# RWKV norm items of the last six tiles: all in front of the output projection, or between its tiles

## The chip, the core and the metric

One core of a Trainium2 chip. The metric is device time of the whole program in microseconds (us). The engines are TensorE (PE in the rows, PEld its weight loads), VectorE (DVE), ScalarE (ACT), GpSimd (POOL) and SyncE (SP), which issues most transfers. Each engine runs its own list of instructions in the order in which they are written; what one needs from another it awaits on semaphores.

## What is computed

One layer of an encoder over 1536 tokens (1024 and 512), in fp32. A combined projection feeds two head groups. The RWKV group is a scan, the HGRN group a chunkwise recurrence in two directions. Both are normalized per head and gated, put side by side, and projected out; a second norm and a routed mixture of experts follow. What the change concerns, from the reference:

```python
y = ((y - mean) * lax.rsqrt(var + LNX_EPS)).reshape(B, T, D_RWKV)      # RWKV group, per head of 64
y = y * lnx_w + lnx_b + bonus * v                                      # shortened
y_a = y * g
o = o * lax.rsqrt(jnp.mean(o * o, axis=-1, keepdims=True) + HGRN_NORM_EPS) * gnorm_w   # HGRN group
y_b = o * jax.nn.silu(gate)
x = x + jnp.einsum('btc,cd->btd', jnp.concatenate([y_a, y_b], axis=-1), w_out[i])
h2 = _rms_norm(x, norm2_w[i])                                          # then routing and experts
```

## The kernel before

The program runs in stages: projection and RWKV scan, then `mix_hgrn_project_out` (from 1230 us), then the plan of the routing and the experts (from about 1700 us). The change is in the second of these.

That stage works on 12 tiles of 128 tokens. It contains three things.

- **The HGRN recurrence**, 12 steps `c`. Each step has `scores` (TensorE, many small products, then a mask on VectorE), `turn_k` (transposes of the keys, copied out by ScalarE), `grow` (the state product on TensorE, L2095, and the state update on VectorE, L2306), `out` (the step's output, L2105 and L2106) and `prep` (four multiplications on VectorE for a step two ahead, L2279 to L2289). A tile's HGRN output is complete when both directions have passed it, so tiles finish in the order 3, 4, 2, 5, 1, 6, 0, 7, 9, 10, 8, 11: two after each of steps 4, 5, 6, 7, 10 and 11. Tile numbers `n` below count in this order.
- **Norm items.** One RWKV item and one HGRN item per tile. An RWKV item: `r_sum` (GpSimd adds the two directions, L1930), `n_sq` (ScalarE squares, L2190), `n_ss` (VectorE reduces per head and scales, L2326 and L2329; ScalarE takes the root, L2199), `n_inv` (VectorE: reciprocal L2339 and scaling into `wide`, L2346), `n_wide` (TensorE transposes four blocks into the bank `ps_x`, L2121; ScalarE reads it back with weight and bias in four activations, L2211), `r_gate` (VectorE adds the bonus and multiplies the gate, L2351 and L2353). `r_next` issues the loads of later items on SyncE. An HGRN item: square (ScalarE, L2194), sums of squares by four small matmuls (L2113), root and reciprocal, factors spread into `wide` (ScalarE, L2204), transposes into `ps_x` (L2121), then two multiplications on VectorE (L2359, which reads `ps_x`, and L2363).
- **Output tiles.** Each multiplies a tile's 1024 normalized columns by `w_out` in two output halves (`half`, L2141). For the first six tiles the RWKV part is done ahead (`r_half`, L2130, "early halves", with `r_evict` on ScalarE and `r_add` of the residual on GpSimd). Then `x1` (VectorE, L2369 and L2370), its square and sum (ScalarE, L2226), `msq` and `h2n` (VectorE, L2379, L2384, L2386), two `turn`s (TensorE transposes of h2 into `ps_x`, L2150; ScalarE copies, L2235), `routed` (router product, L2157), and per two tiles the routing choice (`choose`, `weigh`, `rank`, `place`).

There is one bank `ps_x`. RWKV transposes, HGRN transposes and both turns of an output tile take it in program order; each must wait until the one before has been read.

What sets the order is `fillers` and `schedule`. `schedule` writes the recurrence step by step, and in four gaps of each step takes entries from the front of the list `fillers`, in order, until a budget is spent (2 up to step 4, 6 after it, counted by hand-written costs). An entry may carry the step that it needs. Every engine runs the same sequence, each its own part of it. In the kernel before, `fillers` first lists all 12 RWKV items with the early halves in between, then for each tile n its HGRN item n+1 and its output.

Of the kernel before, what the change touches and what calls it, by code (L numbers as in the profile page):

```python
# [15 lines left out]
ALU = mybir.AluOpType  # L16
# [3 lines left out]
P = 128  # L20
# [100 lines left out]
class Kernel:  # L121
# [1530 lines left out]
    def mix_hgrn_project_out(self):  # L1652
# [9 lines left out]
        UNITS = ITEMS + TILES  # L1662
        LAST_PAIR = TILES // 2 - 1
        RING_B, RING_G, RING_X = 2, 2, 3
        EARLY = 6
        with ExitStack() as ctx:
# [77 lines left out]
            is_r = lambda k: k < ITEMS  # L1744
# [16 lines left out]

            def summed(t):

                c = max(t, mirror(t))
                return bank_o.done(("o", c, int(t != c)))
# [7 lines left out]
            def fillers():  # L1773

                out = []
                for i in range(ITEMS + 5):
                    if 0 <= i - 6 < EARLY:
                        out.append(("r_evict", (i - 6, 0), 0, -1))
                    if 0 <= i - 7 < EARLY:
                        out.append(("r_add", (i - 7,), 0, -1))  # L1780
                    if 0 <= i - 8 < EARLY:
                        out.append(("r_load", (i - 8,), 0, -1))
                    if 0 <= i - 5 < EARLY:
                        out.append(("r_half", (i - 5, 1), 3.5, -1))
                    for name, k, cost in (("r_sum", i + 1, 0), ("n_inv", i - 2, 0), ("r_next", i, 1.0), ("n_sq", i, 0),
                                          ("n_ss", i - 1, 0.9), ("n_wide", i - 3, 1.1), ("r_gate", i - 4, 0)):
                        if 0 <= k < ITEMS:
                            out.append((name, (k,), cost, -1))
                    if 0 <= i - 5 < EARLY:
                        out.append(("r_evict", (i - 5, 1), 0, -1))  # L1790
                        out.append(("r_half", (i - 5, 0), 3.5, -1))
                ready = lambda n: max(FINISHED[n], mirror(FINISHED[n])) if n < TILES else 0

                def norm(name, n, cost=0.0):
                    if n < TILES:
                        out.append((name, (ITEMS + n,), cost, ready(n)))
# [5 lines left out]
                def route(name, n, *more):  # L1802
                    g = (n - 1) // 2 - 1
                    if n % 2 and 0 <= g < LAST_PAIR:
                        out.append((name, (g,) + more, 0.4 if name == "rank" else 0, 0))
                norm("n_sq", 0)
# [1053 lines left out]
```

How the kernel before makes its waits and increments, by code:

```python
    def waits(self, eng, *waits):  # L218
        for w in waits:
            if w is not None:
                eng.wait_ge(*w)
# [19 lines left out]
    def make_constants(self, pool, made):  # L241
        nc = self.nc
        nc.gpsimd.memset(self.ident[:], 0.0).then_inc(made, 1)
        nc.gpsimd.memset(self.headsum[:], 1.0).then_inc(made, 1)
        nc.gpsimd.memset(self.centre[:], -1.0 / RH).then_inc(made, 1)
        pool.wait_ge(made, 3)
        nc.gpsimd.affine_select(out=self.ident[:], in_=self.ident[:], compare_op=ALU.not_equal, fill=1.0,
                                base=0, pattern=[[-1, P]], channel_multiplier=1).then_inc(made, 1)
# [3 lines left out]
                                fill=0.0, base=-RH, pattern=[[0, RH]], channel_multiplier=1).then_inc(made, 1)  # L254
        nc.gpsimd.affine_select(out=self.centre[:, 0:RH], in_=self.centre[:, 0:RH], compare_op=ALU.is_gt,
                                fill=0.0, base=RH, pattern=[[0, RH]], channel_multiplier=-1).then_inc(made, 1)
        nc.gpsimd.affine_select(out=self.centre[:, RH:], in_=self.centre[:, RH:], compare_op=ALU.is_ge,
                                fill=0.0, base=-RH, pattern=[[0, RH]], channel_multiplier=1).then_inc(made, 1)
        pool.wait_ge(made, 8)
        nc.gpsimd.affine_select(out=self.centre[:], in_=self.centre[:], compare_op=ALU.not_equal, fill=1.0 - 1.0 / RH,
                                base=0, pattern=[[-1, P]], channel_multiplier=1).then_inc(made, 1)
```

## Time and profile before

| | us |
|---|---|
| median of three runs (2422.94 to 2430.99) | 2429.05 |
| the profiled execution: its own time | 2425.25 |
| span from first to last instruction in it | 2423.6 |
| TensorE busy in the span | 2266.9 (94%) |
| VectorE | 1028.8 (42%) |
| ScalarE | 719.3 (30%) |
| GpSimd | 418.3 (17%) |

The mean TensorE clock granted in that execution is 0.968 of full speed. The page cuts the span into 40 slices of 60.6 us; a digit is the busy share in tenths, and PEclk the granted clock in tenths. All numbers of the argument come from this one execution. In rows of the timeline the columns are the start in us, the duration, engine and line, operation, the tile written and the tiles read, shape and count, and in brackets how long the engine had been idle before and what ended that. An x8 of fp32 matmuls means four products in two passes each. Successive matmuls overlap a little, so the step from one group to the next is shorter than the duration printed.

### The profile page before, as it was taken

The numbers are of one execution on the slowest core, as the hardware profiler recorded it, in microseconds if no ns is written. First come the engines' busy times: TensorE is split into PE (matmuls) and PEld (weight loads), VectorE is DVE, ScalarE is ACT, GpSimd is POOL, SyncE is SP. The second block draws the span as 40 slices with busy tenths as digits, with TensorE's granted clock in tenths as the row PEclk, the third lists the DMA queues.
The fourth block names the chain that finished last, engine by engine and source line by source line (L and its number), as shares of the span: only waits on it lengthen the run. The fifth ranks groups of instructions, "written<-read, shape, count | busy, mean of one in ns | idle before, by whom it ended". The sixth has DMA issues, their size and how long they took to land. (4 is left out here: it accounts for less than half of the span.)

```text
span 2423.6 us, 64805 instructions
## 1 busy us (share of the span) xinstructions
PE 2266.9 (94%) x28110; PEld 1485.1 (61%) x28110; DVE 1028.8 (42%) x2175; ACT 719.3 (30%) x1446; POOL 418.3 (17%) x520
## 2 busy tenths in 40 slices
PE   7989999989999999999968888995899999999997
PEld 4444544445555555555556656753788888888883
DVE  3236777634745645645645645543111111111115
ACT  4224554534544534534512312221000000000003
POOL 1002222200000000000012100012433334333331
PEclk9999999999999999999969988997899999999999
DMA  4113343533342432432366733251899999999986
GB/s 137 35 49 130 133 153 122 190 71 90 90 125 65 117 99 69 121 95 68 109 193 179 214 111 102 92 184 48 325 360 358 332 360 332 357 331 357 363 308 227
DMA packets 359836, 436.48 MB, mean 180 GB/s; under 512 B 164896, under 2 KB 296112, under 8 KB 351408
## 3 DMA queue, kind: packets, MB, share of 16 engines
q1 hardware_dynamic: 343232, 397.94, 48.2%
q0 software_dynamic: 14256, 35.04, 5.9%
q8 instruction: 190, 3.11, 0.6%
q10 hardware_dynamic: 2112, 0.01, 0.1%
q14 instruction: 46, 0.38, 0.1%
HBM read 329.87 MB, written 102.93 MB: 179 GB/s over the span
## 5 line engine op out<-in xcount | busy, mean ns | idle before, releaser
L1161 PE MATMUL h_pp<-hT,r_wcol 128*128 128x512 f32 x832 | 414.1, 621 | 9.1 <-ACT h_iraw L1289 9.1
L2715 PE MATMUL e_ps_gu<-e_xT,e_wg 128*128 128x128 f32 x2048 | 236.6, 277 | 18.3 <-DVE e_xT L2790 18.3
L2715 PEld LDWEIGHTS e_ps_gu<-e_xT,e_wg 128*128 128x128 f32 x2048 | 233.8, 194 | 18.8 <-DVE e_xT L2790 18.8
L2715 PEld LDWEIGHTS e_ps_gu<-e_xT,e_wu 128*128 128x128 f32 x2048 | 233.7, 192 | 14.8 <-issue 14.8
L2715 PE MATMUL e_ps_gu<-e_xT,e_wu 128*128 128x128 f32 x2048 | 233.9, 275 | 0.0
L2724 PE MATMUL e_ps_y<-e_wd,e_hid 128*128 128x512 f32 x512 | 225.1, 593 | 1.1 <-DVE e_hid L2804 1.1
L1161 PEld LDWEIGHTS h_pp<-hT,r_wcol 128*128 128x128 f32 x832 | 142.1, 190 | 130.2 <-issue 109.2
L500 PE MATMUL h_pp<-hT,r_wcol 128*128 128x512 f32 x480 | 209.0, 593 | 1.3 <-DVE hT L770 1.3
L2797 DVE TENSOR_SCALAR e_y<-e_ps_y,e_row 128x512 f32<-128x512 f32 x32 | 24.0, 750 | 336.0 <-PE e_ps_y L2724 336.0
L2724 PEld LDWEIGHTS e_ps_y<-e_wd,e_hid 128*128 128x128 f32 x512 | 95.0, 191 | 108.3 <-issue 108.3
L500 PEld LDWEIGHTS h_pp<-hT,r_wcol 128*128 128x128 f32 x480 | 90.3, 190 | 109.7 <-issue 108.0
L2560 POOL DMA_INDIRECT e_x<-h,e_idx x140 | 136.4, 974 | 60.8 <-issue 30.8
L2763 ACT ACTIVATE e_silu<-e_ps_gu 128x512 f32<-128x512 f32 x32 | 19.1, 597 | 424.4 <-PE e_ps_gu L2715 424.3
L2141 PE MATMUL o_ps_out<-o_wout,y 128*128 128x512 f32 x288 | 140.1, 633 | 0.2 <-DVE y L2363 0.2
L1903 POOL MEMSET g_mask<- 128x256 f32 x1 | 0.3, 311 | 744.6 <-POOLq L1025 744.6
L1338 ACT ACTIVATE m_v<-m_ps_x 32x256 f32<-32x256 f32 x192 | 71.9, 374 | 145.1 <-PE m_ps_x L1220 143.4
L2804 DVE TENSOR_TENSOR e_hid<-e_ps_gu,e_silu 128x512 f32<-128x512 f32 x32 | 22.1, 692 | 211.1 <-PE e_ps_gu L2715 211.1
L752 POOL TENSOR_TENSOR r_spans<-r_spans 128x512 f32<-128x512 f32 x24 | 42.0, 1769 | 373.0 <-DVE r_spans L842 373.0
L500 PE MATMUL r_pp<-hT,r_wcol 128*128 128x512 f32 x240 | 105.4, 592 | 0.0
L2141 PEld LDWEIGHTS o_ps_out<-o_wout,y 128*128 128x128 f32 x288 | 56.3, 206 | 58.7 <-issue 58.7
L2759 ACT ACTIVATE e_y<-e_ps_y,e_row 128x512 f32<-128x512 f32 x32 | 22.0, 687 | 205.3 <-PE e_ps_y L2724 205.3
L500 PEld LDWEIGHTS r_pp<-hT,r_wcol 128*128 128x128 f32 x240 | 45.6, 190 | 56.9 <-issue 56.9
(374 smaller groups left out, 3456.8 us busy)
## 6 DMA issues: line engine op xcount, KB each, us to landing
e_wg<-in_moe_w_gate_dram SPq DMA_DIRECT2D x32, 2048.0 KB
e_wu<-in_moe_w_up_dram SPq DMA_DIRECT2D x32, 2048.0 KB, 14.6
e_wd<-in_moe_w_down_dram SPq DMA_DIRECT2D x32, 2048.0 KB
r_wcol<-in_w_in_dram SPq DMA_DIRECT2D x35, 512.0 KB, 5.3
ar<-r_ar SPq DMA_DIRECT2D x24, 512.0 KB, 2.7
kb<-r_kb SPq DMA_DIRECT2D x24, 512.0 KB, 2.8
m_ar<-ar SPq DMA_DIRECT2D x48, 256.0 KB, 4.7
m_kb<-kb SPq DMA_DIRECT2D x48, 256.0 KB, 3.5
```

The source lines that it names most:

```text
L500: last = nc.tensor.matmul(pp[k % SPANS][:], wcol[q][:, c], self.hT[:, c, s * SPAN:(s + 1) * SPAN], start=c == 0, stop=c == KT - 1)
L752: nc.gpsimd.tensor_tensor(gx[d][:], gi[d][:], sg[d][:], ALU.subtract).then_inc(*pool_aux.inc(f"gx{d}"))
L1161: last = nc.tensor.matmul(pp[n % 2][:], wcol[(k + 2) % 3][:, c], self.hT[:, c, span(s)], start=c == 0, stop=c == KT - 1)
L1338: last = nc.scalar.activation(out, ps_ru[quad[q]], ACT.Copy)
L2141: last = nc.tensor.matmul(ps_out[:, h * SPAN:(h + 1) * SPAN], y[:, k, tile(FINISHED[n])], wout[:, k, h * SPAN:(h + 1) * SPAN], start=k == ...
L2560: self.nc.gpsimd.indirect_dma_start(self.e_x[u][:, g], None, self.h2.rearrange("t (q e) -> (t q) e", q=4), bass.IndirectOffsetOnAxis(ap=se ...
L2715: last = nc.tensor.matmul(ps[:, q * P:(q + 1) * P], w[u][:, c, q * P:(q + 1) * P], xT[u][:, c * P:(c + 1) * P], start=c == 0, stop=c == KT ...
L2724: last = nc.tensor.matmul(ps_y[:, n * 512:(n + 1) * 512], hid[u][:, q * P:(q + 1) * P], wd[u][:, q, n * 512:(n + 1) * 512], start=q == 0, ...
L2759: return nc.scalar.activation(y[u][:, 0:512], ps_y[:, 0:512], ACT.Copy, scale=gate[u])
L2763: made = nc.scalar.activation(silu[:], ps_g, ACT.Silu)
L2797: return nc.vector.tensor_scalar(y[u][:, 512:], ps_y[:, 512:], gate[u], None, ALU.mult)
L2804: made = nc.vector.tensor_tensor(hid[u][:], ps_u, silu[:], ALU.mult)
```

## The change

Only the RWKV items of tiles 0 to 5, which have early halves, stay in front. The items of tiles 6 to 11 are taken apart and written between the steps of output tiles 0 to 5, one item per tile: in tile n the item 6 + n is scaled and transposed, and gated before the tile's second turn. In the new list `SEQ`, which numbers all norm items in one row, RWKV and HGRN items alternate from there on, so that each kind has one of the two buffers of `sq`, `var`, `wide`, `bv` and `gt`. The square of an HGRN item is written one tile earlier than before (n + 2 instead of n + 1). The loads tied to `r_next` of later items move to the first six: the second half of `w_out`, the first x tiles, the clearing of the routing slots and the small router weights.

```diff
-        UNITS = ITEMS + TILES
+        EARLY = 6
+        LEAD = EARLY
+        SEQ = [("r", k) for k in range(LEAD)] + [("h", 0)]
+        for n in range(1, TILES):
+            SEQ += [("r", LEAD + n - 1)] * (LEAD + n - 1 < ITEMS) + [("h", n)]
+        UNITS = len(SEQ)
...
-                for i in range(ITEMS + 5):
-                    if 0 <= i - 6 < EARLY:
-                        out.append(("r_evict", (i - 6, 0), 0, -1))
-                    if 0 <= i - 7 < EARLY:
-                        out.append(("r_add", (i - 7,), 0, -1))
-                    if 0 <= i - 8 < EARLY:
-                        out.append(("r_load", (i - 8,), 0, -1))
-                    if 0 <= i - 5 < EARLY:
-                        out.append(("r_half", (i - 5, 1), 3.5, -1))
-                    for name, k, cost in (("r_sum", i + 1, 0), ("n_inv", i - 2, 0), ("r_next", i, 1.0), ("n_sq", i, 0),
-                                          ("n_ss", i - 1, 0.9), ("n_wide", i - 3, 1.1), ("r_gate", i - 4, 0)):
-                        if 0 <= k < ITEMS:
-                            out.append((name, (k,), cost, -1))
-                    if 0 <= i - 5 < EARLY:
-                        out.append(("r_evict", (i - 5, 1), 0, -1))
-                        out.append(("r_half", (i - 5, 0), 3.5, -1))
...
+                def more(name, k, cost=0.0):
+                    if LEAD <= k < ITEMS:
+                        out.append((name, (at["r", k] if name[0] == "n" or name == "r_gate" else k,), cost, 0))
...
+                for i in range(LEAD + 5):
+                    early("r_evict", i - 6, 0, 0)
+                    early("r_add", i - 7, 0)
+                    early("r_load", i - 8, 0)
+                    early("r_half", i - 5, 3.5, 1)
+                    lead("r_sum", i + 1)
+                    lead("n_inv", i - 2)
+                    lead("r_next", i, 1.0)
+                    lead("n_sq", i)
+                    lead("n_ss", i - 1, 0.9)
+                    lead("n_wide", i - 3, 1.1)
+                    lead("r_gate", i - 4)
+                    early("r_evict", i - 5, 0, 1)
+                    early("r_half", i - 5, 3.5, 0)
...
                 norm("n_sq", 0)
                 norm("n_ss", 0, 0.9)
+                more("n_sq", LEAD)
                 norm("n_inv", 0)
+                more("n_ss", LEAD)
                 norm("n_wide", 0, 1.1)
+                norm("n_sq", 1)
                 for n in range(TILES + 1):
-                    norm("n_sq", n + 1)
+                    k = LEAD + n
+                    more("r_sum", k + 1)
+                    more("r_next", k)
+                    more("n_inv", k)
                     late("h2n", n - 1, 0)
...
                     norm("n_inv", n + 1)
                     late("half", n, 3.5, 0, 1)
+                    more("n_wide", k, 1.1)
+                    more("n_sq", k + 1)
                     norm("n_wide", n + 1, 1.1)
+                    norm("n_sq", n + 2)
                     route("choose", n, 1)
                     if n >= EARLY:
                         late("half", n, 3.5, 1, 0)
                     route("choose", n, 2)
                     if n < TILES - 1:
                         route("weigh", n)
+                    more("r_gate", k)
                     late("turn", n - 1, 1.1, 1)
                     late("half", n, 3.5, 1, 1)
+                    more("n_ss", k + 1)
                     late("x1", n, 0)
...
-                        elif k < PAIRS + RING_X:
-                            load_x(k - PAIRS)
-                        elif k == KY:
+                        if RING_X <= k < 2 * RING_X:
+                            load_x(k - RING_X)
+                        if PAIRS <= k + 2 < KY:
+                            load_wout(k + 2)
+                        if k == LEAD - 2:
...
-                        elif k == KY + 1:
+                        if k == LEAD - 1:
...
-                        if k >= ITEMS - PAIRS:
-                            load_wout(k - ITEMS + KY)
```

Left out are the waits and buffer indices that follow from the new numbering (`num(k)` in place of `k`), `g_full`, and a shortened `load_g`, which load the same tiles into the same buffers. In the new program all line numbers from here on are 29 to 32 higher.

How this stands on TensorE in output tile 1, from the sums for the next item (L2113) on. L2150 is the first turn of the tile before, L2141 an output half, L2121 HGRN transposes. Before:

```order
L2113 MATMUL o_ps_y<-allsum,o_sq 128x1 x4
L2150 MATMUL o_ps_x<-ident,o_x 128x128 x4
L2141 MATMUL o_ps_out<-o_wout,y 128x512 x4
L2121 MATMUL o_ps_x<-ident,o_wide 128x128 x4
L2073 MATMUL o_ps_s<-e_wg 32x32 x3
```

And now, from the end of that step's scores on (L2110). L2117 is the keys' turn, L2150 now the transposes of norm items, L2179 the second turn, L2170 an output half, L2134 the recurrence's out:

```order
L2110 MATMUL o_ps_s<-e_wg,e_wd 128x32 x8
L2117 MATMUL o_ps_k<-ident,e_wd 128x128 x4
L2150 MATMUL o_ps_x<-ident,o_wide 128x128 x8
L2179 MATMUL o_ps_x<-ident,o_x 128x128 x4
L2170 MATMUL o_ps_out<-o_wout,y 128x512 x4
L2134 MATMUL o_ps_o<-e_wd,e_wu 128x128
```

Where HGRN transposes stood alone and scores followed, the transposes of an RWKV item and of an HGRN item now stand in a row (x8), and the second turn right behind them: three users of `ps_x` without other work between.

VectorE in the same tile, from x1 to h2. Before (L2369 and L2370 are x1, L2320 and L2306 the recurrence's out and state update, L2386 is h2):

```order
L2369 TENSOR_TENSOR y<-o_ps_out,y 128x4x128
L2370 TENSOR_TENSOR y<-o_ps_out,y 128x4x128
L2391 TENSOR_TENSOR logits<-o_ps_y,o_rbias 128x36
L2320 TENSOR_TENSOR y<-y,o_ps_o 128x4x128
L2306 SCALAR_TENSOR_TENSOR e_wg<-e_wg,g_upto,o_ps_k 128x128 x4
L2379 TENSOR_SCALAR o_rq<-o_ss 128x1
L2384 RECIPROCAL o_rq<-o_rq 128x1
L2386 SCALAR_TENSOR_TENSOR o_x<-y,o_rq,o_n2w 128x1024
```

And now (L2358 and L2361 are an RWKV item's reduction, L2371 and L2378 its reciprocal and scaling, L2401 and L2402 are x1, L2418 is h2):

```order
L2350 TENSOR_TENSOR y<-y,o_ps_o 128x4x128
L2336 SCALAR_TENSOR_TENSOR e_wg<-e_wg,g_upto,o_ps_k 128x128 x4
L2358 TENSOR_REDUCE o_var<-o_sq 128x8
L2361 TENSOR_SCALAR o_var<-o_var 128x8
L2401 TENSOR_TENSOR y<-o_ps_out,y 128x4x128
L2402 TENSOR_TENSOR y<-o_ps_out,y 128x4x128
L2423 TENSOR_TENSOR logits<-o_ps_y,o_rbias 128x36
L2411 TENSOR_SCALAR o_rq<-o_ss 128x1
L2371 RECIPROCAL o_var<-o_var 128x8
L2378 TENSOR_TENSOR o_wide<-y,o_var 128x2x128 x2
L2416 RECIPROCAL o_rq<-o_rq 128x1
L2418 SCALAR_TENSOR_TENSOR o_x<-y,o_rq,o_n2w 128x1024
```

The recurrence's out and state update have moved from behind x1 to in front of it, an RWKV reduction stands between them and x1, and an RWKV reciprocal and scaling stand between the mean square (L2411) and h2.

## Rows read from the trace of the kernel before

**Rows 1.** Stretches, core 0: length, busy us (instructions) by engine, PEclk, DMA, GB/s

```profile
1310.00:1347.00 37.00, 36.22 (x340) 26.82 (x340) 19.35 (x38) 11.86 (x28) 8.60 (x7) 1.00 0.66 199
1372.00:1402.00 30.00, 15.19 (x148) 14.14 (x144) 20.01 (x43) 11.97 (x32) 2.69 (x2) 0.71 0.49 141
1580.00:1620.00 40.00, 39.69 (x173) 24.02 (x172) 16.49 (x59) 10.56 (x20) 4.36 (x4) 1.00 0.48 168
```

**Rows 2.** TensorE's waits, 1230 to 1670: total us, times, longest

```profile
PE o_ps_y L2113 <- ACT o_sq L2194: 12.1, 5, 3.9
PE o_ps_x L2121 <- ACT y L2211: 7.2, 2, 5.3
...
PE o_ps_x L2121 <- ACT o_wide L2204: 5.3, 1, 5.3
PE o_ps_out L2130 <- DVE y L2353: 5.0, 1, 5.0
```

**Rows 3.** Timeline of TensorE, last early half to first HGRN item

```profile
1368.12 3.60 PE L2130 MATMUL o_ps_out<-o_wout,y 128*128 128x512 f32 x8
...
1376.11 0.60 PE L2121 MATMUL o_ps_x<-ident,o_wide 128*128 128x128 f32 x4
...
1398.82 1.12 PE L2121 MATMUL o_ps_x<-ident,o_wide 128*128 128x128 f32 x4 [5.34 <-ACT o_wide L2204]
```

**Rows 4.** Timeline of TensorE, output tiles 0 to 2, then step 11

```profile
1401.59 5.54 PE L2141 MATMUL o_ps_out<-o_wout,y 128*128 128x512 f32 x8 [0.16 <-DVE y L2363]
...
1437.24 0.47 PE L2105 MATMUL o_ps_o<-e_wd,e_wu 128*128 128x128 f32 x2
...
1439.10 1.06 PE L2095 MATMUL o_ps_k<-e_wu,e_wg 128*128 128x128 f32 x8
1442.19 1.25 PE L2113 MATMUL o_ps_y<-allsum,o_sq 128*128 128x1 f32 x8 [2.03 <-ACT o_sq L2194]
1443.31 1.09 PE L2150 MATMUL o_ps_x<-ident,o_x 128*128 128x128 f32 x4
1444.20 4.65 PE L2141 MATMUL o_ps_out<-o_wout,y 128*128 128x512 f32 x8
1448.69 0.60 PE L2121 MATMUL o_ps_x<-ident,o_wide 128*128 128x128 f32 x4
1449.12 0.60 PE L2088 MATMUL o_ps_k<-ident,e_wd 128*128 128x128 f32 x4
...
1553.56 0.66 PE L2088 MATMUL o_ps_k<-ident,e_wd 128*128 128x128 f32 x4 [1.22 <-DVE e_wg L2306]
```

**Rows 5.** Timeline of VectorE: an RWKV item, then output tiles 1 and 2

```profile
1306.94 0.76 DVE L2346 TENSOR_TENSOR o_wide<-y,o_var 128x256 f32<-128x256 f32 x2
1307.61 0.68 DVE L2326 TENSOR_REDUCE o_var<-o_sq 128x8 f32<-128x512 f32 x1
...
1309.48 0.68 DVE L2351 TENSOR_TENSOR y<-y,o_bv 128x512 f32<-128x512 f32 x1
...
1435.74 0.69 DVE L2369 TENSOR_TENSOR y<-o_ps_out,y 128x512 f32<-128x512 f32 x1 [3.12 <-PE o_ps_out L2141]
...
1440.20 1.12 DVE L2306 SCALAR_TENSOR_TENSOR e_wg<-e_wg,g_upto,o_ps_k 128x128 f32<-128x128 f32 x4 [0.20 <-PE o_ps_k L2095]
...
1441.86 1.28 DVE L2386 SCALAR_TENSOR_TENSOR o_x<-y,o_rq,o_n2w 128x1024 f32<-128x1024 f32 x1
...
1449.33 0.75 DVE L2359 SCALAR_TENSOR_TENSOR y<-y,o_gn,o_ps_x 128x512 f32<-128x512 f32 x1 [5.23 <-PE o_ps_x L2121]
...
1452.15 0.42 DVE L2279 TENSOR_TENSOR g_k<-e_wg,g_decay 128x256 f32<-128x256 f32 x1
...
1454.23 1.22 DVE L2289 TENSOR_TENSOR e_wu<-e_wg,g_upto 128x1024 f32<-128x1024 f32 x1
```

**Rows 6.** Timeline of ScalarE: an RWKV item's read of `ps_x`; a tile's square

```profile
1308.65 1.49 ACT L2211 ACTIVATE y<-o_ps_x,o_lnb,o_lnw 128x128 f32<-128x128 f32 x4
...
1437.06 1.06 ACT L2226 ACTIVATE o_x<-y 128x1024 f32<-128x1024 f32 x1 [4.11 <-DVE y L2370]
```

More of the change, by code:

```diff
@@ L1760, in goes_to, with g_full @@
                 return t, t < mirror(t) if d else t > mirror(t)
+            def g_full(p):
+                return g_loaded[p % RING_G], sum(32 if is_r(q) else 16 for q in range(p % RING_G, p + 1, RING_G))
             def summed(t):
@@ L1775, in fillers, with lead, early @@
                 out = []
[L1776 to L1792 removed]
+                at = {item: p for p, item in enumerate(SEQ)}
+                ready = lambda n: max(FINISHED[n], mirror(FINISHED[n])) if n < TILES else 0
+                def lead(name, k, cost=0.0):
+                    if 0 <= k < LEAD + (name == "r_sum"):
+                        out.append((name, (k,), cost, -1))
+                def early(name, n, cost, *more):
+                    if 0 <= n < EARLY:
+                        out.append((name, (n,) + more, cost, -1))
                 def norm(name, n, cost=0.0):
                     if n < TILES:
[L1796 removed]
+                        out.append((name, (at["h", n],), cost, ready(n)))
+                def more(name, k, cost=0.0):
+                    if LEAD <= k < ITEMS:
+                        out.append((name, (at["r", k] if name[0] == "n" or name == "r_gate" else k,), cost, 0))
                 def late(name, n, cost, *more):
@@ L2197, in n_ss @@
                         r = var[k % 2][:, 0:2 * PAIRS if is_r(k) else PAIRS]
-                        self.waits(eng, dve_var.at("var", k) if is_r(k) else bank_y.done(("ss", k)))
+                        self.waits(eng, dve_var.at("var", num(k)) if is_r(k) else bank_y.done(("ss", k)))
                         nc.scalar.activation(r, r, ACT.Sqrt).then_inc(*act_root.inc("root"))
@@ L2210, in n_wide @@
                             for i in range(PAIRS):
-                                last = nc.scalar.activation(rwkv(k)[:, i], ps_x[:, i * P:(i + 1) * P], ACT.Identity,
+                                last = nc.scalar.activation(rwkv(num(k))[:, i], ps_x[:, i * P:(i + 1) * P], ACT.Identity,
                                                             scale=lnw[:, i:i + 1], bias=lnb[:, i:i + 1])
@@ L2323, in n_ss @@
                         r = var[k % 2]
+                        if k >= 2 and not is_r(k - 2):
+                            self.waits(eng, act_wide.at("wide", num(k - 2)))
                         if is_r(k):
@@ L2331, in n_ss @@
                         else:
-                            self.waits(eng, bank_y.full(("ss", k)), act_wide.ago("wide", k - ITEMS, 2))
+                            self.waits(eng, bank_y.full(("ss", k)))
                             nc.vector.tensor_scalar(r[:, 0:PAIRS], ps_y[:, 0:PAIRS], 1.0 / P, EPS_H, ALU.mult, ALU.add
```

59 lines of the change are left out of this document (29 added, 30 removed).

## The prediction

> **What bounds the kernel now.** I read the 40 slices of the page first: TensorE's row is 9 nearly everywhere and falls to 6 and 8 only between about 1210 and 1520 us, where its clock row falls too. The rest (projections and scan before, experts after) isn't touched by the change, so I looked at this stretch alone. In its front part, recurrence steps with the early output halves between them, TensorE has no slack: 36.22 of 37 us busy at clock 1.00. Then comes a hole: between 1372 and 1402 it is busy for 15.19 of 30 us, at clock 0.71 [rows 1]. The late output tiles are full again, 39.69 of 40 at 1.00 [rows 1]. So whatever moves out of the hole is paid in full if it lands in a full part, and free only where TensorE waits anyway. TensorE's waits [rows 2] name what ends them. In the hole it is ScalarE reading the transposes of RWKV items (7.2 us in two waits) and the first HGRN item's factors (5.3). In output tiles 0 to 4 it is five waits for the square of the next HGRN item, 12.1 us together.
>
> The order of events in the hole [rows 3]: the last early half starts at 1368.12 and ends near 1371.6; scores and the first turn of step 6 follow; from 1376.11 on TensorE does little but transpose items 8 to 11, each transpose waiting until ScalarE has emptied the one bank `ps_x`. The first HGRN item follows, and the first output half starts at 1401.59 [rows 4].
>
> **What the change does to the front.** Items 6 to 11 leave. At the end of the last early half the old list has done everything that the new list has done at the end of recurrence step 5, plus two transposes of RWKV items (6 and 7). A transpose of four blocks takes 0.44 on TensorE, start to next start (1448.69 to 1449.12, [rows 4]). The new list loses some cover, since step 5 now has no fillers: TensorE waits 1.2 for VectorE's state update, as in the bare step at 1553.56 [rows 4]. So the new list is there at 1371.6 - 0.9 + 1.2 = 1371.9. Next stands the first HGRN item. Its sums of squares take TensorE 0.8, and before its transposes I take the wait of the same place before, 5.3 [rows 3]; VectorE's gates are gone from in front of it, but step 6's prep (3.30, from 1452.15 to 1455.45 [rows 5]) and a state update (1.12) are queued there now. That gives 1378.0. Then its transposes (0.44), scores and first turn of step 6 (1371.6 to 1376.1: 4.6 [rows 3]), the second item's sums (0.8) and the low clock after a wait. That clock is 1.2 instead of 2.4 GHz for the next few microseconds: eight passes of an output half took 5.54 at 1401.59 and 4.65 at 1444.20 against 3.60 at 1368.12 [rows 3, 4], and the small work before them is stretched too; I take 3.0 (2 to 4) for each long wait. The first output half then starts at 1386.8, which is 14.8 earlier. The old list had by then also done an out and a state product of step 6, 2.7 (1437.24 to about 1440.0 [rows 4]). Gain in front: **12.1 us**.
>
> The loads pulled forward (the second half of `w_out`, x tiles, slots, router weights) now share the queue with the first RWKV items. What TensorE waits for there is the first gate on VectorE, 5.0 [rows 2], whose own loads were issued before any of them. I cost them at nothing; if they slow VectorE or its loads all the same, that wait grows, by up to 3 as I allow.
>
> **What the change does to output tiles 0 to 5.** Each now carries one RWKV item.
> - *TensorE's own work:* six transposes of 0.44, **2.6**. They were in the hole, partly behind waits; here they cost in full.
> - *The bank, first time:* in tiles 0 to 2 the RWKV transposes and the next HGRN transposes stand back to back (x8 in the order of after). The second four wait for ScalarE's four activations, 1.49 [rows 6] and a handoff, 1.6 each. In tile 4 a state product (0.9) lies between and 0.7 is left; in tiles 3 and 5 out and product (2.7) cover it. Together **5.5**.
> - *The bank, second time:* the transposes of the normalized tile now come right behind the HGRN ones in tiles 1 to 5, and wait until VectorE has read the bank: 0.75 [rows 5] and handoffs if VectorE is free (1.0, tiles 1 and 4), about 1.6 where a prep or a state update (1.12 [rows 5]) is in front (tiles 2, 3, 5). In the old list a turn and an out, or scores, lay between (1448.69, then 1449.12 [rows 4]). Together **6.8**.
> - *The chain from an output half to the next tile's turn:* x1, its square, mean square, root, h2, transposes. In tile 1 of before, the state product ends at 1440.16 and the turn starts at 1443.31, 3.15 later [rows 4]. In the new order VectorE does behind that product the state update, then an RWKV reduction pair (0.68 and 0.17 with gaps, 0.89), then x1 (two of 0.69, 1.3), and ScalarE the square (1.06 and a read of the sum, 1.2); between mean square and h2 stand the RWKV inverse and scaling (0.99, of which the root hid 0.45, so 0.55) [rows 5, 6]. 3.15 + 0.89 + 1.3 + 1.2 + 0.55 = 7.1, less the router product (1.7) that TensorE now does inside it: 2.3 more. Tile 0 gets the gate (1.40), the reduction and the 0.55, less what overlaps the half: 2.3. In tiles 2 and 4 the next scores (4.0) cover most, but their mask (1.2) stands before the mean square: 1.1 and 1.6. In tile 3 the next step's prep (3.30) falls between x1 and the mean square: 3.5. In tile 5 it does so too, but half a product of tile 6 (3.43) covers it: 1.7. Together **12.5**.
>
> The square of an HGRN item is now made a tile earlier, so the five waits of 12.1 vanish by name. I count no gain for it: at 1442.19 the wait ends, and the turn at 1443.31 follows those sums at once, because h2 is finished only then [rows 4, 5]. The chain is next in line.
>
> In a sentence apart: the Trainium skill, Perfetto Trace Analysis, section Optimizing Tensor Performance, says that independent matmul groups should rotate through several PSUM banks, so that emptying one overlaps the next group. By that rule six more groups through the single `ps_x` are the wrong way, and the two bank terms above are what it would cost here; rows 2 agree, with 7.2 us of just such waits.
>
> Tiles 6 to 11 and the experts keep their work and their full clock; a shift before them passes through. **Sum:** 2.6 + 5.5 + 6.8 + 12.5 - 12.1 = +15.3, on this execution's own 2425.25, so 2440.5. That execution lies 3.8 below the median of the three runs (2429.05), by which it would be 2444; I forecast 2442.
>
> **Bounds.** The low clock of each long wait is 2 to 4: over six tiles, 6 either way. Whether waits of 1.0 to 1.6 also drop the clock is not shown: one of 1.22 didn't (1553.56, in a stretch at full clock), one of 2.03 did (1442.19) [rows 4]. If they do, two such waits close together cost about 2 more in each of five tiles, 10 in all; if not, nothing. I take nothing, nearer to the row of 1.22. The chain term could shrink to nothing if VectorE runs ahead of TensorE in these tiles.
>
> **Rivals.**
> 1. *No change that can be measured.* The bank terms and transposes stand (14.9) but the chain term is nil, because the earlier squares let TensorE catch up: +2.8, 2428. For it: VectorE is busy less than half of this stretch. Against it: VectorE's order is fixed, and gate, reduction and scaling stand in front of x1 and h2 there.
> 2. *Faster.* The waits for squares really go (12.1), the chain hides behind recurrence work, and the front gain stays: -12.1 - 12.1 + 14.9 = -9.3, 2416. It decides at one place: whether h2 is ready when the next item's sums are done. At 1443.31 before, it was ready with nothing to spare, and the change puts 0.55 to 3.3 us in front of it. The Trainium skill, Perfetto Trace Analysis, section Optimization Strategy, says that interleaving stretches with different bottlenecks may help; the hole is such a stretch and by that rule this rival is the outcome. The rows agree that the hole exists, but the tiles it is mixed into are themselves bound by VectorE's and ScalarE's chain.
> 3. *Slower still.* Short bank waits drop the clock as well: +25, 2450.
>
> The order of after shows the items moved as described, so I give no chance to the change not taking place.
>
> **Chances.** Forecast 0.54, rival 1 0.23, rival 2 0.15, rival 3 0.08. A measurement of this kernel can tell about 0.3%, 7.3 us, from no change. The forecast and rival 3 lie beyond it on the slow side, with a little of the forecast's spread inside: slower 0.60, same 0.25, faster 0.15. For 8 in 10 the range cuts rival 2 and rival 3 through: 2417 to 2455. Cases on the slow side alone span 2432 to 2455.
>
> **What would show it.** Right in front: TensorE's first output half near 1387 and no run of RWKV transposes behind the last early half. Right in the tiles: new waits of 1.0 to 1.6 for ScalarE's four activations and for VectorE's read of `ps_x`; the waits for squares gone and waits on h2 in their place, the longest in tiles 0 and 3 (7 to 8 us). Wrong: h2 waits under 3 us throughout, or the first output half later than 1395. From recurrence step 10 on both should do the same work at full clock, but for half of tile 6 that moves behind step 11.

## The result, and the profile after

The changed kernel takes 2451.28 us (median of six executions), the kernel before 2429.2 beside it: a ratio of 1.0083 [1.0068, 1.0099], so slower by 0.8%. One of the six took 8310.91, for a reason that isn't known, and stands outside the ratio. The profiled execution took 2444.63, its span is 2443.0 against 2423.6.

Where the time went is read best between two fixed points that both kernels have: the first scores of recurrence step 0, and the experts' first matmul. Ahead of the one and behind the other, both do the same work. The columns are start, duration, engine, line, operation, and in brackets the wait ahead of it. After:

```profile
1245.78 0.33 PE L2102 MATMUL o_ps_s<-e_wg 128*32 128x32 f32 x6 [14.61 <-DVE e_wd L2315]
...
1723.99 6.18 PE L2747 MATMUL e_ps_gu<-e_xT,e_wg 128*128 128x128 f32 x38 [18.27 <-DVE e_xT L2822]
```

Before:

```profile
1244.53 0.33 PE L2073 MATMUL o_ps_s<-e_wg 128*32 128x32 f32 x6 [15.04 <-DVE e_wd L2285]
...
1703.73 9.97 PE L2715 MATMUL e_ps_gu<-e_xT,e_wg 128*128 128x128 f32 x64 [18.35 <-DVE e_xT L2790]
```

The stretch between them grew from 459.2 to 478.2, by **19.0**; that is nearly all of the 19.4 by which the spans differ. The first output half cuts it in two. TensorE's timeline at that place, after (compare [rows 3, 4]):

```profile
1371.98 1.05 PE L2142 MATMUL o_ps_y<-allsum,o_sq 128*128 128x1 f32 x8 [0.61 <-ACT o_sq L2224]
1376.84 1.12 PE L2150 MATMUL o_ps_x<-ident,o_wide 128*128 128x128 f32 x4 [3.81 <-ACT o_wide L2234]
...
1387.32 1.87 PE L2142 MATMUL o_ps_y<-allsum,o_sq 128*128 128x1 f32 x8 [1.20 <-ACT o_sq L2224]
1389.05 5.65 PE L2170 MATMUL o_ps_out<-o_wout,y 128*128 128x512 f32 x8
```

From the stage's start to the first output half it was 157.06 (1401.59 - 1244.53) and is 143.27. Less the 2.7 of step 6 that the old list had done by then, the front gained **11.1**. From there to the experts it was 302.14, or 304.8 with those 2.7, and is 334.94: the output tiles lost **30.1**.

TensorE's waits in the changed kernel, 1230 to 1700 (total, times, longest), beside [rows 2]:

```profile
PE o_ps_x L2179 <- DVE o_x L2418: 17.7, 7, 6.9
...
PE o_ps_x L2179 <- DVE y L2391: 6.0, 5, 1.5
PE o_ps_x L2150 <- ACT y L2241: 5.9, 4, 1.7
PE o_ps_y L2142 <- DVE q_pos L1630: 4.8, 1, 4.8
...
PE o_ps_y L2142 <- ACT o_sq L2224: 1.8, 2, 1.2
```

The five waits for squares (12.1) are down to 1.8 in two. In their place stand waits for h2 (17.7, where the kernel before has 3.6), for VectorE's and ScalarE's reads of `ps_x` (6.0 and 5.9), and one of 4.8 (2.0 before) for the bank of the sums, which VectorE frees only when its routing work, queued behind a prep, is done. The stretches (busy time of each engine, granted clock, DMA), after:

```profile
1372.00:1402.00 30.00, 22.08 (x166) 17.59 (x167) 11.67 (x26) 5.42 (x13) 1.26 (x1) 0.72 0.29 85
1402.00:1430.00 28.00, 18.82 (x161) 12.99 (x159) 12.54 (x25) 7.14 (x16) 1.26 (x1) 0.88 0.47 139
1430.00:1480.00 50.00, 40.25 (x261) 28.18 (x262) 23.54 (x57) 10.70 (x24) 1.27 (x1) 0.83 0.44 133
1480.00:1530.00 50.00, 38.30 (x264) 27.80 (x263) 28.62 (x87) 16.00 (x34) 5.35 (x5) 0.83 0.38 116
```

and the last two of them before:

```profile
1430.00:1480.00 50.00, 45.89 (x309) 33.34 (x309) 24.27 (x64) 12.85 (x26) 0.00 (x0) 0.90 0.37 112
1480.00:1530.00 50.00, 44.77 (x305) 31.87 (x304) 28.54 (x97) 15.26 (x29) 6.28 (x6) 0.93 0.38 122
```

The hole between 1372 and 1402 is fuller (22.08 for 15.19, [rows 1]), and the tiles behind it are emptier, 38.30 for 44.77 in the last stretch, and at a lower clock. Why h2 is late is seen on VectorE. Output tile 0, whose second half ends on TensorE near 1408.0:

```profile
1407.64 1.12 DVE L2336 SCALAR_TENSOR_TENSOR e_wg<-e_wg,g_upto,o_ps_k 128x128 f32<-128x128 f32 x4
1408.67 0.69 DVE L2383 TENSOR_TENSOR y<-y,o_bv 128x512 f32<-128x512 f32 x1
1409.39 0.69 DVE L2385 TENSOR_TENSOR y<-y,o_gt 128x512 f32<-128x512 f32 x1
1410.00 0.68 DVE L2358 TENSOR_REDUCE o_var<-o_sq 128x8 f32<-128x512 f32 x1
1410.72 0.17 DVE L2361 TENSOR_SCALAR o_var<-o_var 128x8 f32<-128x8 f32 x1
1410.80 0.69 DVE L2401 TENSOR_TENSOR y<-o_ps_out,y 128x512 f32<-128x512 f32 x1
...
1413.60 0.76 DVE L2378 TENSOR_TENSOR o_wide<-y,o_var 128x256 f32<-128x256 f32 x2
1414.28 0.15 DVE L2416 RECIPROCAL o_rq<-o_rq 128x1 f32<-128x1 f32 x1
1414.46 1.28 DVE L2418 SCALAR_TENSOR_TENSOR o_x<-y,o_rq,o_n2w 128x1024 f32<-128x1024 f32 x1
```

x1 (L2401) could begin at 1408.0 and begins at 1410.80, behind a state update, an RWKV gate and an RWKV reduction; an RWKV scaling stands once more in front of h2. What TensorE does meanwhile, in tiles 0 and 1:

```profile
1415.81 1.11 PE L2179 MATMUL o_ps_x<-ident,o_x 128*128 128x128 f32 x4 [6.90 <-DVE o_x L2418]
1416.71 5.40 PE L2170 MATMUL o_ps_out<-o_wout,y 128*128 128x512 f32 x8
...
1426.50 0.60 PE L2150 MATMUL o_ps_x<-ident,o_wide 128*128 128x128 f32 x4
1428.84 0.63 PE L2150 MATMUL o_ps_x<-ident,o_wide 128*128 128x128 f32 x4 [1.74 <-ACT y L2241]
1430.40 0.94 PE L2179 MATMUL o_ps_x<-ident,o_x 128*128 128x128 f32 x4 [0.93 <-DVE y L2391]
1431.12 5.03 PE L2170 MATMUL o_ps_out<-o_wout,y 128*128 128x512 f32 x8
```

It waits 6.90 for h2, and the half behind that runs in part at 1.2 GHz (5.40 instead of 3.60). Then come the three users of `ps_x` in a row with their two waits of 1.74 and 0.93, and again a slow half.

### The profile page after: what moved, and what is told of

The parts are those of the page before. It is cut to its first block and busy times, and to the rows that moved or that the text cites. A ratio compares the mean times of both kernels' runs of the same rounds, so it can differ in the third digit from the quotient of the medians.

```text
span 2443.0 us, 64805 instructions
## 1 busy us (share of the span) xinstructions
PE 2274.8 (93%) x28110; PEld 1488.1 (61%) x28110; DVE 1024.6 (42%) x2175; ACT 720.4 (29%) x1446; POOL 415.4 (17%) x520
## 5 line engine op out<-in xcount | busy, mean ns | idle before, releaser
L2747 PE MATMUL e_ps_gu<-e_xT,e_wg 128*128 128x128 f32 x2048 | 235.7, 276 | 18.3 <-DVE e_xT L2822 18.3
L2170 PE MATMUL o_ps_out<-o_wout,y 128*128 128x512 f32 x288 | 143.4, 646 | 0.0
L2170 PEld LDWEIGHTS o_ps_out<-o_wout,y 128*128 128x128 f32 x288 | 57.9, 212 | 60.4 <-issue 60.4
```

What stands on the lines that cost most here:

```text
L2170: last = nc.tensor.matmul(ps_out[:, h * SPAN:(h + 1) * SPAN], y[:, k, tile(FINISHED[n])], wout[:, k, h * SPAN:(h + 1) * SPAN], start=k == ...
L2747: last = nc.tensor.matmul(ps[:, q * P:(q + 1) * P], w[u][:, c, q * P:(q + 1) * P], xT[u][:, c * P:(c + 1) * P], start=c == 0, stop=c == KT ...
```

## The experiments

Each kernel below is measured against the kernel before on the same chip. The stretch is the one from above, step 0's scores to the experts' first matmul, in one profiled execution: it locates a cost, while the ratio carries the verdict. The last column is the sum of the twelve output halves of tiles 0 to 5, which is 43.2 at full clock. One execution scatters: up to the first output half the changed kernel and its variants do nearly the same work, and without idle passes there they took 141.9 to 146.8 for it. So differences of under 5 in the stretch settle nothing by themselves.

| kernel | ratio to before, 95% interval | stretch | twelve halves |
|---|---|---|---|
| before | 1 | 459.2 | 53.6 |
| changed | 1.0083 [1.0068, 1.0099] | 478.2 | 56.8 |
| left_out | other experts' work | 448.7 | 51.6 |
| vector | other experts' work | 471.5 | 55.2 |
| chain | 1.0049 [1.0032, 1.0065] | 469.5 | 55.0 |
| bank | 1.0047 [1.0031, 1.0063] | 469.8 | 54.3 |
| both | 1.0034 [1.0021, 1.0047] | 464.8 | 54.1 |
| turn | 1.0068 [1.0048, 1.0088] | 476.7 | 55.2 |
| all | 1.0034 [1.0021, 1.0046] | 472.7 | 54.9 |
| square | 1.0021 [1.0006, 1.0037] | 465.5 | 55.6 |
| warm | 1.0052 [1.0036, 1.0068] | 472.4 | 52.3 |
| both_warm | 1.0050 [1.0027, 1.0073] | 473.0 | 50.9 |
| before_warm | 0.9977 [0.9963, 0.9991] | 445.1 | 45.0 |
| both_idle_o | 0.9963 [0.9945, 0.9981] | 456.2 | 48.0 |

### The six items left out

```diff
-            SEQ += [("r", LEAD + n - 1)] * (LEAD + n - 1 < ITEMS) + [("h", n)]
+            SEQ += [("h", n)]
...
-                    more("n_inv", k)
...
-                    more("n_wide", k, 1.1)
-                    more("n_sq", k + 1)
...
-                    more("r_gate", k)
...
-                    more("n_ss", k + 1)
```

> The changed kernel without the normalization and the gate of RWKV items 6 to 11 (their squares, reductions, scalings, transposes and gates are left out; their sums and loads stay), so that output tiles 6 to 11 use unnormalized values. The front and the loads are those of the changed kernel, the output tiles carry no RWKV item. Theory: only the front gain is left, 9.8, and the tiles run as before or a little better: 2414 to 2421. Rival A (loads cost it): 2440 or more. Rival B (the place of the tiles against the recurrence steps is what costs): 2435 or more.

Measured: 448.7 in the stretch, 10.5 less than before. Its total, 2462.8, says nothing here: other values reach the router, and the part from the experts' first matmul on took 761.2 instead of 719.9. Against the changed kernel the six items cost 478.2 - 448.7 = **29.5**. So the front gain is real, and the loads pulled forward (rival A) and the tiles' new place against the recurrence (rival B) do not use it up: this kernel has both. Cut at the first output half, its front gains 12.5 (141.89 for 157.06, less the 2.7) and its tiles lose 2.0 (306.79 for 304.8). One thing goes beyond what the expectation says: with the items, their loads of bonus and gate are gone too (six of each instead of twelve); the next kernel has them.

### VectorE's part alone

```diff
                     def n_wide(k):
+                        if is_r(k) and num(k) >= LEAD:
+                            return
...
-                        if is_r(k):
+                        if is_r(k) and num(k) < LEAD:
                             self.waits(eng, bank_x.full(("wide", k)), (scales_loaded, 16 * 3))
```

> The changed kernel without the transposes and ScalarE's four activations of RWKV items 6 to 11; VectorE's reduction, inverse, scaling and gate of these items stay where they are, so output tiles 6 to 11 use values without the normalization's second half and the experts' part is not comparable. What counts is the stretch from the first scores of recurrence step 0 to the experts' first matmul: 459.2 in the kernel before, 478.2 in the changed one, 448.7 with the six items left out. Theory (both the VectorE pieces in the chain to h2 and the shared ps_x cost, and overlap in part): 461 to 468. Rival A (ps_x does nearly all): 454 or less. Rival B (VectorE's pieces do nearly all): 474 or more.

Measured: 471.5, above the expected 461 to 468 and below rival B's 474. With VectorE's pieces in place, and no RWKV transposes or activations in the tiles, 22.8 of the 29.5 are there. But 3.2 of these lie ahead of the first output half (146.44 for 143.27 in the changed kernel), where the two do the same. From there to the experts it takes 325.04, left_out 306.79 and the changed kernel 334.94: VectorE's pieces cost 18.3, transposes and ScalarE's reads add 9.9. Its waits, 1300 to 1600 (the changed kernel has 15.9 and 6.0 there), show that VectorE makes the tiles late in two ways, by h2 and by its read of the bank:

```profile
PE o_ps_x L2181 <- DVE o_x L2420: 15.9, 6, 6.9
PE o_ps_x L2181 <- DVE y L2393: 9.1, 5, 3.4
```

### Moving the pieces

*chain*: VectorE's RWKV pieces out of the path from x1 to h2.

```diff
-                    more("n_inv", k)
                     late("h2n", n - 1, 0)
...
+                    more("n_inv", k)
                     norm("n_inv", n + 1)
+                    more("r_gate", k - 1)
...
                     norm("n_wide", n + 1, 1.1)
+                    more("n_ss", k + 1)
...
-                    more("r_gate", k)
...
-                    more("n_ss", k + 1)
```

> The changed kernel, with VectorE's RWKV pieces of items 6 to 11 taken out of the chain from x1 to h2: reduction (0.89) behind the HGRN scaling, inverse and scaling (0.99) and gate (1.40) behind h2. TensorE's order keeps its transposes where they are. Theory (the loss is three things: VectorE's RWKV pieces in front of x1 and h2, transposes that share ps_x, and the low clock after each wait): about 1.4 to 2.4 less in each of five or six tiles, 8 to 13 in all, so 2438 to 2444, with the waits of the first turns on h2 down from 17.7 to under 10 and those on ps_x (6.0 and 5.9) still there. Rival A (the loads pulled forward cost it): no change, 2451. Rival B (the tiles now stand elsewhere against the recurrence steps, and prep and state updates, not RWKV pieces, make h2 late): under 3 less, 2448 to 2451.

*bank*: the RWKV transposes out of the row of three.

```diff
-                    more("n_wide", k, 1.1)
...
                     late("msq", n, 0)
+                    more("n_wide", k, 1.1)
```

> The changed kernel, with the RWKV transposes of a tile moved from between its two halves to behind its router product, where TensorE waits for h2 anyway; the gate of an item then stands one tile later in the place it has now. Theory: the waits of 5.9 on ScalarE's four activations vanish, those of 6.0 on VectorE's read stay where HGRN transposes and a turn still stand back to back; 6 to 9 less with the clock, 2442 to 2446. Rival A (loads): 2451. Rival C (short bank waits are hidden in the chain anyway): 2449 to 2451, with the same time put down to h2.

*both*: the two edits together.

> Both edits of chain and bank. Theory: they add, 14 to 22 less, 2430 to 2437, near the kernel before (2429). Rival A (loads): 2451. Rival B (recurrence work makes h2 late): 2445 or more.

Measured: chain took 8.7 out of the stretch (8.3 by the ratios: 0.0034 x 2429), bank 8.4 (8.7 by the ratios), gains of the size that the theory had. The waits on h2 fell from 17.7 to 12.0 in chain, not to under 10 as expected, and the waits on ScalarE's activations from 5.9 to nothing in bank. But together they took 13.4 (11.9 by the ratios), not 17: the total, 2435.84, lies in the theory's range, but the gain is under its 14 to 22, and its claim that the two add isn't borne out. In bank and in both, VectorE's read of `ps_x` was waited for 8.9 instead of 6.0, up to 3.4 at once, since VectorE had other work in front of it. One queue, VectorE's, serves both waits.

*turn*: the second turn behind the half instead of ahead of it, in output tiles 0 to 5.

```diff
-                    late("turn", n - 1, 1.1, 1)
-                    late("half", n, 3.5, 1, 1)
+                    late("turn", n - 1 if n >= EARLY else -1, 1.1, 1)
+                    late("half", n, 3.5, 1, 1)
+                    late("turn", n - 1 if n < EARLY else -1, 1.1, 1)
```

> The changed kernel, with the second turn of the normalized tile moved from behind the HGRN transposes to behind the second output half (output tiles 0 to 5 only), so that VectorE's read of ps_x is covered by that half. Theory: the five waits on VectorE's read, 6.0, vanish; ScalarE's eviction of the turn falls behind the half, in front of the router product, beside x1 on VectorE; 4 to 8 less than the changed kernel with the clock, 2443 to 2447. Rival (the two bank waits are hidden in the chain to h2): under 2 less, with the waits on h2 longer by as much.

*all*: chain, bank and turn.

> The edits of chain, bank and turn together: no two users of ps_x stand back to back any more, and no RWKV piece of VectorE stands in front of x1 or h2. In the kernel with the first two, 8.9 of waits on VectorE's read of ps_x were left. Theory (each wait is a cost of its own): 5 to 10 less than that kernel, 2426 to 2431, level with the kernel before. Rival (the chain from x1 to h2 sets the pace whatever stands beside it): 2434 to 2437, with the waits on h2 longer by what the bank waits lose.

Measured: in turn the waits on VectorE's read vanished, but 4.1 for ScalarE's eviction of the turn came in their place, and the gain, 1.5 in the stretch and 3.6 by the ratios, is not resolved (the intervals overlap). With all three edits the ratio is that of both, 1.0034, so the theory fell: the router product now waits for the eviction (1300 to 1600).

```profile
PE o_ps_y L2187 <- ACT o_h2T L2266: 6.9, 5, 2.2
PE o_ps_x L2180 <- DVE o_x L2419: 6.6, 4, 3.8
```

The rival's mechanism isn't what happened either: the waits on h2 got shorter, to 6.6 from 9.5 in *both*. The bank wait went from one reader of `ps_x` to the other. (The profiled execution of this kernel is its slowest; its stretch reads high.)

### The square a tile earlier, alone

In the kernel before:

```diff
                 norm("n_wide", 0, 1.1)
+                norm("n_sq", 1)
...
-                    norm("n_sq", n + 1)
...
                     norm("n_wide", n + 1, 1.1)
+                    norm("n_sq", n + 2)
```

> The kernel before with the square of each HGRN item made one output tile earlier, as in the changed kernel; nothing else. The prediction counted no gain for it, since h2 is next in line behind the 12.1 of waits for squares. Theory: under 3 less than before, 2424 to 2429. Rival (the earlier squares are worth what the waits were, and hid as much of the changed kernel's loss): 8 to 12 less, 2415 to 2419.

Measured: slower, by 0.2% (5.1 by the ratio) and by 6.3 in the stretch, which neither side expected. Of the waits for squares (12.1) 2.1 are left, and waits for h2 (10.8 up to 1600, 1.8 before) stand in their place, which is what the prediction meant by next in line. The loss has its place on VectorE, in output tile 0:

```profile
1417.31 1.11 DVE L2307 SCALAR_TENSOR_TENSOR e_wg<-e_wg,g_upto,o_ps_k 128x128 f32<-128x128 f32 x4
1418.34 0.68 DVE L2370 TENSOR_TENSOR y<-o_ps_out,y 128x512 f32<-128x512 f32 x1
```

The square of item 2 may only follow the recurrence step that completes its rows. The list is kept in order, so everything behind the square waits for that step too: the second output half and x1 now come behind the state update (L2307), where in the kernel before x1 ran ahead of it. The changed kernel has the same hold, and so has left_out, whose tiles lose 2.0 in all: without RWKV items between the tiles, the hold costs little in the new order. What it costs together with them wasn't measured by itself.

### The clock

Idle passes on TensorE, whose results nobody reads, in the places where it waits; nothing else changed. *warm*, in the changed kernel:

```diff
+                    def warm(n, count):
+                        if count:
+                            self.waits(eng, bank_x.free(("turn", n, 0)))
+                        for _ in range(count):
+                            nc.tensor.matmul(ps_x[:, 0:SPAN // 2], wout[:, 0, 0:P], wout[:, 0, 0:SPAN // 2], start=True, stop=True)
...
                     def turn(n, h):
+                        if h == 0:
+                            warm(n, {0: 10, 1: 4, 2: 4, 3: 2, 4: 4}.get(n, 0))
```

and `warm(num(k) - 2, {5: 8}.get(num(k), 0))` ahead of the sums.

> The changed kernel with idle products added on TensorE, whose results nobody reads: passes of 128x256 into ps_x before the first turn of output tiles 0 to 4 (10, 4, 4, 2 and 4 of them) and 8 before the sums of HGRN item 5, where TensorE waits. Between 1372 and 1530 the halves took 5.0 to 5.8 instead of 3.60 at clock 0.72 to 0.88. Theory (a third of the loss is the low clock behind the long waits): the waits shrink by the work put in, the halves return to 3.60, and 5 to 12 are gained: 2439 to 2446. Rival (the clock costs little, the waits themselves set the pace): 2450 or more, since VectorE's chain ends no earlier and the added passes run past it.

*before_warm*, the same in the kernel before, ahead of the sums and of the first HGRN transposes:

> The kernel before with the same idle passes in its own waits: 10 before the first HGRN transposes (5.3), 8, 4, 4, 4 and 4 before the sums of HGRN items 2 to 6 (3.9 and 2.0 each), 2 before the first turn of tile 3. Nothing else is changed. Theory: the output halves behind those waits took 4.65 to 6.17 instead of 3.60; with full clock 4 to 10 are gained, 2419 to 2425, faster than both kernels. Rival (the passes only take the place of the wait, and the chain ends when it did): 2427 or more.

*both_warm*, the same on top of chain and bank:

> The edits of chain and bank together, and idle passes of 128x256 on TensorE in the waits that are left: 8 before the first HGRN transposes, 8, 4, 3 and 3 before the first turns of output tiles 0, 1, 2 and 4, and 8 before the sums of HGRN item 5. Theory (the low clock is a cost of its own, 5.8 of the stretch in the changed kernel): 4 to 8 less than without them, 2428 to 2432, level with the kernel before. Rival (with the pieces rearranged the chain sets the pace and the clock nothing): 2435 or more.

*both_idle_o*, as both_warm, the passes in the tiles going to another bank:

```diff
-                            self.waits(eng, bank_x.free(("turn", n, 0)))
+                            self.waits(eng, bank_o.done(last_out[0]))
...
-                            nc.tensor.matmul(ps_x[:, 0:SPAN // 2], wout[:, 0, 0:P], wout[:, 0, 0:SPAN // 2], start=True, stop=True)
+                            nc.tensor.matmul(ps_o[:, 0:PAIRS // 2], wout[:, 0, 0:P], wout[:, 0, 0:SPAN // 2], start=True, stop=True)
```

> As both_warm, but the idle passes in the tiles go to ps_o, whose last product ScalarE or VectorE has long read, instead of ps_x: in both_warm they waited themselves for ScalarE's four activations on ps_x (12.9 in five waits, 4.8 the longest) and so ran past h2. Theory (the low clock is a cost of its own): the waits on ScalarE vanish, the first halves of the tiles come down from 5.1 to 6.0 towards 3.60, the stretch from step 0's scores to the experts takes 457 to 461 where both took 464.8, 2428 to 2432 in all. Rival (with the pieces rearranged the chain sets the pace, and the clock nothing): 464 or more in the stretch, 2435 or more in all.

Measured: warm gained 5.8 in the stretch and 7.5 by the ratios, with the twelve halves at 52.3 instead of 56.8; they did not all return to 3.60 as expected. before_warm is faster than before, ratio 0.9977, though its executions spread from 2408 to 2424 and the profiled one is the fastest, so its stretch shows what is possible rather than what is usual. both_warm missed: no gain, because the passes themselves waited for ScalarE's read of `ps_x` (12.9 in five waits) and then ran past h2, in tile 3 like this:

```profile
1494.12 6.57 PE L2187 MATMUL o_ps_x<-o_wout 128*128 128x256 f32 x16 [4.85 <-ACT y L2257]
```

With the passes in `ps_o` that is gone, and both_idle_o takes 2420.82 where the kernel before took 2430.16 beside it, 0.9963 [0.9945, 0.9981]: faster than the kernel before and the changed one, by more than expected (2428 to 2432), and 17 us below the run *both* by the ratios (0.0071 x 2429). The stretch shows only 8.6 of that (456.2 for 464.8); its execution, of 2428.66, is among the slow ones of this kernel. Output tile 0 there:

```profile
1412.47 3.70 PE L2190 MATMUL o_ps_o<-o_wout 128*128 128x256 f32 x16
1416.40 0.66 PE L2198 MATMUL o_ps_x<-ident,o_x 128*128 128x128 f32 x4 [0.23 <-DVE o_x L2437]
...
1421.44 3.60 PE L2181 MATMUL o_ps_out<-o_wout,y 128*128 128x512 f32 x8
...
1426.92 3.60 PE L2181 MATMUL o_ps_out<-o_wout,y 128*128 128x512 f32 x8
```

The wait for h2 is 0.23 instead of 6.90, filled by 3.70 of passes, and the halves behind it take 3.60. Since the kernel before gains from idle passes too, and the intervals of before_warm and both_idle_o overlap, nothing here shows that the change, once its pieces are well placed, is worth anything over the old order.

## Why the prediction was right, and where it was wrong

The direction and the two mechanisms that it names held: the front gains, the tiles lose more, through the shared bank and through the chain to h2. It missed the low clock, which it put at nothing, and what the earlier square does to the order. The sizes, by its own terms:

| term | predicted | measured in the trace |
|---|---|---|
| front gain | 12.1 | 11.1 |
| transposes on TensorE | 2.6 | not apart |
| bank, first time | 5.5 | 5.9 in four waits |
| bank, second time | 6.8 | 6.0 in five waits |
| chain to h2 | 12.5 | 8.6 |
| low clock behind the tiles' waits | 0, 6 either way | about 4.3 |
| a state update in tile 0 | 0 | 1.1 |
| from step 10 on | 0 | 1.6 |
| sum | +15.3 | +19.0 |

With the 2.6 of the transposes taken over as predicted, the right column adds up to the 19.0 of the stretch. It does so by construction, since idle and busy time of TensorE make up the whole. It tells where the time stands, not what each term would give back: chain and bank together gave back 13.4, not 17. And that the prediction's sum is only 3.7 off is in part luck, as the chain's term was 3.9 too large and the clock's 4.3 too small.

**The front.** Told from the start of the stage, which is 1.25 later in this execution (1245.78 for 1244.53), the list was done with step 5 at 1370.1, predicted 1371.9, and the first transposes came at 1375.6 for 1378.0, as they waited 3.81 and not 5.3. The first output half came at 1387.8 instead of 1386.8, so what was in hand was lost again: 1.20 is the wait for the second item's square, and the rest the slow clock, at which the scores of step 6 took 7.1 (1377.89 to 1385.02) instead of 4.0. The run without the six items confirms the term: its own front gains 12.5.

**The bank.** Both terms were right to 0.8. The Trainium skill, Perfetto Trace Analysis, section Optimizing Tensor Performance, says that independent groups should rotate through several PSUM banks. The trace agrees, with these two waits (11.9) where three groups share one bank. The kernel bank, which takes one of the three away, is 0.36% faster than the changed kernel by the ratios; no run here gives `ps_x` a second bank.

**The chain was over-sized.** TensorE's wait before the first turn, and before the sums ahead of it, by tile. It was 4.59, 2.03, 2.03, 3.16, 2.03 and 0 in tiles 0 to 5. It is 6.90, 4.15, 2.42, 6.03, 2.42 and 0.47. The differences are 2.3, 2.1, 0.4, 2.9, 0.4 and 0.5, against 2.3, 2.3, 1.1, 3.5, 1.6 and 1.7 predicted. Tiles 0, 1 and 3 were near, with 0 and 3 the longest as said. In tiles 2, 4 and 5 the scores, or half a product of tile 6, hid more of VectorE's pieces than I allowed. In left_out these waits are 14.4 in the six tiles together, 13.8 before and 22.4 in the changed kernel, so 8.0 of the 8.6 come with the RWKV items. Tile 3 is the exception. Most of its wait is for the bank of the sums, behind the prep that the prediction saw coming, and left_out has it without any RWKV piece; in the changed kernel and in left_out:

```profile
1497.98 1.84 PE L2142 MATMUL o_ps_y<-allsum,o_sq 128*128 128x1 f32 x8 [4.81 <-DVE q_pos L1630]
```

```profile
1485.28 1.84 PE L2135 MATMUL o_ps_y<-allsum,o_sq 128*128 128x1 f32 x8 [4.81 <-DVE q_pos L1630]
```

**The clock was the term that failed.** The prediction took nothing for it in the tiles, with 6 either way as a bound, which holds. Compare the stretch from the first output half to the scores of step 10: 143.45 before (1401.59 to 1545.04) and 165.68 after (1389.05 to 1554.73). TensorE waits for 14.0 of it before and 35.6 after; of the 21.6 more, 20.5 are the bank and the chain, and 1.1 is a wait of 1.22 for a state update in tile 0 (less one of 0.16 that went). TensorE is busy for 129.52 before and 130.15 after, though at full clock the changed kernel's work there is 3.7 less: 2.7 of step 6 and 2.6 of transposes more, 9.0 of tile 6 (below) less. So some 4.3, an estimate from these figures, is work at 1.2 instead of 2.4 GHz; the mean granted clock fell from 0.90 to 0.86. The halves alone show 3.2 of it (56.8 - 53.6). The idle passes show from the other side that the lower level is a cost of its own. The Trainium skill, Perfetto Trace Analysis, section Matmul Optimizations, says that the matmul engine scales its power with its use and that matmuls should run back to back. The runs agree: from the first output half to step 10 the granted clock is 0.92 in warm for 0.86 in the changed kernel, and 0.95 in both_idle_o for 0.87 in *both*.

**The earlier square was not free.** "I count no gain for it" was right as to a gain, and left out a loss: alone, in the old order, the step costs 6.3 in the stretch, where the in-order list waits with it. The half of tile 6 that the hold moves behind step 11 is no part of the loss: it is worth 9.0 (two half products of 3.43, a router product of 1.7, a turn of 0.44), and from the scores of step 10 to the experts chain takes 167.7 and square 167.8 where the kernel before takes 158.7. (The changed kernel's own execution takes 169.3, the 1.6 in the table.)

**The rivals.** No change, and faster, both needed h2 to be ready early; TensorE waited for it in every tile. The Trainium skill's rule that the prediction set beside the faster rival (Perfetto Trace Analysis, section Optimization Strategy), to mix stretches with different limits, met a mixture in which VectorE's queue, already in the chain that TensorE waits for, got more work. Slower still, 2450, was told for the profiled execution, which took 2444.63; that it meets the median is luck. Its mechanism occurred once in three: of the tiles with two short waits at the bank only tile 1 had a slow half behind them (5.03); in tiles 2 and 4 the half behind waits of 1.69 and 1.09, and 0.80 and 0.94, took 3.60.

**The total.** The terms gave 2440.5 for the profiled execution, which took 2444.63; the forecast of 2442 for the median missed 2451.28 by 9.3, inside the range. Of the 9.3, 4.1 are the miss on the profiled execution. 2.9 more come from the median, which lies 6.65 above the profiled execution here, where 3.8 was taken from the kernel before. The last 2.3 are a step of the prediction without a reason: its sum led to 2444, and it forecast 2442.

## What to carry to other kernels

Work moved out of a hole on the bound engine is free only if every engine it also uses has room where it lands: here TensorE's and ScalarE's share cost 9.9 and VectorE's, an engine that was busy for about half of the time, cost 18.3, as it stood in front of the two results that TensorE waited for. When an engine waits for a chain, place new pieces behind the chain's last link in each queue, not where the list happens to have room, and check which shared bank each reader then frees late. Where the waits can't be removed, idle passes into a bank that nobody is reading can help: here they gave back 17 on top of the 12 of the best moves.

## What was unexpected

- Work that nobody reads made two kernels faster, through the clock: 0.71% on top of both, 0.23% in the kernel before. The same passes in a bank whose reader was late gained nothing (1.0050 for 1.0034).
- Equal short waits end differently: 0.80 and 0.94 in a row were followed by a half of 3.60 in the changed kernel (tile 4), 0.79 and 0.93 in warm by one of 5.29. What decides it stays open. In warm, tile 4, TensorE's timeline:

```profile
1507.43 0.63 PE L2151 MATMUL o_ps_x<-ident,o_wide 128*128 128x128 f32 x4 [0.79 <-ACT y L2250]
1508.99 0.63 PE L2188 MATMUL o_ps_x<-ident,o_x 128*128 128x128 f32 x4 [0.93 <-DVE y L2400]
1509.46 5.29 PE L2171 MATMUL o_ps_out<-o_wout,y 128*128 128x512 f32 x8
```

- Kernels that do the same up to there begin recurrence step 0 anywhere from 1241.3 (bank) to 1253.9 (left_out). A place in the trace, such as "the first half near 1387", should be told from the start of its stage.
- The hold of the earlier square costs 6.3 in the old order and little in left_out. What it costs beside the RWKV items, and why four of the twelve executions of before_warm took 2408 to 2419 and the others about 2423, wasn't settled.
